# Expert weights of a mixture-of-experts layer loaded in their order of use from pair 2 on

**Profiler page.** How to read it: one execution, slowest core, us unless ns; L and a number is a source line. 1 busy time by engine, 2 the same in 40 slices (tenths; PEclk the granted TensorE clock), 3 DMA queues, 4 the chain that set the end, 5 groups by cost and what they waited for, 6 DMA issues and landing times.

```text
span 619.3 us, 7373 instructions
## 1 busy us (share of the span) xinstructions
PE 586.5 (95%) x2498; PEld 243.2 (39%) x2498; DVE 152.3 (25%) x349; ACT 130.6 (21%) x351; POOL 88.4 (14%) x81
## 2 busy tenths in 40 slices
PE   6999889899999999999989898999999999999997
PEld 3454454644333433333333333343333333332445
DVE  1064963530312121120211111112112021111222
ACT  2039246334020201202020202020120202020131
POOL 4024521020210101101010101010110101000410
PEclk9999989999999999999999999999999999999999
DMA  9999936679999999999999999899999999999701
GB/s 333 297 232 364 422 137 247 234 275 390 380 421 421 422 419 422 421 421 422 419 423 419 422 420 423 359 402 420 421 420 420 422 420 422 420 422 423 320 17 51
DMA packets 37612, 225.50 MB, mean 364 GB/s; under 512 B 5513, under 2 KB 8145, under 8 KB 13020
## 3 DMA queue, kind: packets, MB, share of 16 engines
q1 hardware_dynamic: 32272, 218.38, 86.9%
q10 hardware_dynamic: 2956, 4.87, 2.6%
q0 software_dynamic: 2368, 2.06, 1.2%
HBM read 229.15 MB, written 2.12 MB: 373 GB/s over the span
## 4 chain that ended last, share of the span: by engine, by line
PE 66%; DMA 27%; DVE 3%; ACT 2%; issue 1%; SPq 1%; POOL 0%; DVEq 0%; ACTq 0%; POOLq 0%
PE bank L752 25%; DMA ring<-in_w_exp_gate 17%; PE bank L766 12%; PE bank L793 6%; PE bank L499 6%; PE bank L871 5%; DMA pg_space<-in_w_exp_down 4%; DMA ring<-in_w_exp_up 4%; PE bank L589 3%; PE bank L735 1%; DMA ring<-in_w_in 1%; PE bank L688 1%; ACT pg_space L951 1%; PE bank L569 1%; PE bank L779 1%; PE bank L726 1%
## 5 line engine op out<-in xcount | busy, mean ns | idle before, releaser
L752 PE MATMUL bank<-ring,wo_space 128*64 128x512 f32 x832 | 202.6, 596 | 12.9 <-DMA ring<-in_w_exp_gate 11.5
L752 PEld LDWEIGHTS bank<-ring,wo_space 128*64 128x64 f32 x832 | 62.9, 137 | 145.6 <-issue 142.5
L793 PE MATMUL bank<-wo_space 128*128 128x512 f32 x128 | 66.9, 627 | 0.0
L1449 DVE TENSOR_TENSOR xs<-xs,bank 128x512 f32<-128x512 f32 x64 | 43.9, 687 | 82.3 <-PE bank L793 82.3
L766 PE MATMUL bank<-ring,wo_space 128*64 128x512 f32 x256 | 56.9, 595 | 0.7 <-issue 0.7
L766 PE MATMUL bank<-pg_space,wo_space 128*64 128x512 f32 x256 | 56.9, 596 | 0.4 <-DMA pg_space<-in_w_exp_down 0.3
L452 POOL TENSOR_TENSOR wo_space<-zero 128x1024 f32<-128x1024 f32 x15 | 28.5, 1897 | 191.5 <-PE bank L735 183.0
L1064 ACT ACTIVATE wo_space<-bank 128x512 f32<-128x512 f32 x16 | 9.6, 597 | 172.3 <-PE bank L752 172.3
L1453 DVE COPY wo_space<-bank 128x512 f32<-128x512 f32 x16 | 11.1, 692 | 136.5 <-PE bank L766 136.5
L499 PE MATMUL bank<-ring,xo_space 128*128 128x512 f32 x96 | 42.9, 596 | 1.7 <-DMA ring<-in_w_in 1.7
L1072 ACT COPY wo_space<-bank 128x512 f32<-128x512 f32 x16 | 9.4, 586 | 139.8 <-PE bank L779 139.8
(11 more groups left out here) (186 smaller groups left out, 469.2 us busy)
## 6 DMA issues: line engine op xcount, KB each, us to landing
ring<-in_w_exp_gate SPq DMA_DIRECT2D x64, 1024.0 KB, 18.8
ring<-in_w_exp_up SPq DMA_DIRECT2D x40, 1024.0 KB, 17.0
ring<-in_w_exp_down SPq DMA_DIRECT2D x32, 1024.0 KB, 20.6
pg_space<-in_w_exp_down SPq DMA_DIRECT2D x32, 1024.0 KB, 23.2
qn_space<-in_w_exp_up SPq DMA_DIRECT2D x8, 1024.0 KB, 21.0
wo_space<-in_w_exp_up SPq DMA_DIRECT2D x8, 1024.0 KB, 18.0
qh_space<-in_w_exp_up SPq DMA_DIRECT2D x8, 1024.0 KB, 18.8
ring<-in_w_in SPq DMA_DIRECT2D x8, 768.0 KB, 12.7
```

The lines of the kernel that those rows point to most:

```text
L752: mm = pe.matmul(bank[e * SLOTS:(e + 1) * SLOTS, 2 + part, :], xTe[:, 4 * half + k, e * SLOTS:(e + 1) * SLOTS], w[e][:, k, :], start=(half ...
L793: pe.matmul(bank[:, 4 * j + n, :], swT[:, j * P:(j + 1) * P], y_sb[:, n * 512:(n + 1) * 512], start=True, stop=True).then_inc(mix_mm, 1)
L1449: V.tensor_tensor(xn, xn, bank[:, 4 * j + n, :], ALU.add).then_inc(mix_added, 1)
```

**Old kernel.**

| | before |
|---|---|
| time, median of 3 runs | 621.07 us (618.99 to 623.28) |
| time of the profiled execution | 621.11 us |
| its span | 619.3 us |
| TensorE matmul busy | 586.5 us (95%) |
| VectorE, ScalarE, GpSimd busy | 152.3, 130.6, 88.4 us |
| moved by DMA | 225.50 MB, mean 364 GB/s |
| chain that ended last | TensorE 66%, DMA 27% |

**Reference program.**

```python
def hier_moe(h, w_rg, b_rg, w_re, b_re, w_g, w_u, w_d):   # h (256, 1024)
    ...                    # each token picks one group of 8 experts, then 2 experts in it
    def run_block(args):
        xb, e = args
        return (jax.nn.silu(xb @ w_g[e]) * (xb @ w_u[e])) @ w_d[e]
    # w_g, w_u (32, 1024, 512), w_d (32, 512, 1024)
    ...
    return jnp.zeros((T, D), h.dtype).at[tok].add(out_buf[dest] * wflat[order][:, None].astype(h.dtype))
```

**Modification.** The loop of four turns (pairs 2 to 9), in which slots 5 to 11 of a pair are asked for ahead of slots 0 to 4, is dropped, and the loop that asks for slots 0 to 11 in order starts at pair 2. The waits, the places and the number of loads stay.

```diff
-    LEAD_TURNS = 4
...
-            with sp.Fori(0, LEAD_TURNS) as turn:
-                pair_loads(turn * 2 + 2, turn * 2 + 2, False)
-                pair_loads(turn * 2 + 3, turn * 2 + 3, True)
-            with sp.Fori(LEAD_TURNS, PAIRS // 2 - 1) as turn:
+            with sp.Fori(0, PAIRS // 2 - 1) as turn:
                 pair_loads(turn * 2 + 2, turn * 2 + 2, False, range(RING))
                 pair_loads(turn * 2 + 3, turn * 2 + 3, True, range(RING))
```

**Estimate beforehand.** The prediction took the loads as the limit, so idle time of the transfer engines after pair 0 counts: 621.1 + 13.8 + 0.9 - 3.2 = 632.6 us, range 628.5 to 636.5.

**After the run.** Slower: a run takes 2.2% more time than it did.

The changed kernel takes 635.51 us (median of 4 runs, 632.73 to 637.64), the kernel before on the same chip 620.03 us (4 runs, 618.92 to 623.28). The ratio is 1.0219, with a 95% interval of 1.0177 to 1.0261. So it is slower, by 11 to 16 us: clearly by more than 1%, while the interval leaves open whether by 2%.

A forecast was written before the change was run, and what follows sets the result against it.

The forecast's parts named there:

- The loads are the limit from pair 2 on, 30.5 us a pair against 27.3 us of TensorE: From pair 2 on, loads take 30.5 us a pair at about 421 GB/s; TensorE waiting for nothing takes 27.3 us.
- 13.8 us of loads that lay ahead of pair 1's reading of slot 0 are lost: Near the start, loads worth 13.8 us, done before 161.4 us in the kernel before, are all lost.
- The dip where the kernel before turns to the order of use, at pair 10, goes, 3.2 us back: At pair 10, removing the idle stretch where the order turns gives back 3.2 us.
- A further gap of 0.9 us until slot 2 is free: Two slots are done by 166.5 us, the next are free at 167.4 us: another 0.9 us lost.
- TensorE waits 11 to 12 us more: After the buffered lead is used up, TensorE waits about 11 to 12 us more in all than before.
- TensorE doesn't starve at once: After the idle stretch near the start, the buffered lead carries TensorE for some pairs before it waits.
- The way to the other side, about 612 us, if the order of use spares the waits of pairs 5 to 9: Waits of pairs 5 to 9 go, giving about 612 us; faster by over 1% got chance 0.04.

**Why the prediction was right, and which terms were off.**

The prediction was 632.6 us, in 628.5 to 636.5; measured were 635.51 us. The direction and the mechanism were right. The rise was put at 11.5 us and was 15.5 us, so the time lies in the upper part of the range. Each pair's weights are 12 slots of 1 MB; slots 0 to 4 have one place in SBUF, slots 5 to 11 two. The main cause of the slowdown is an idle stretch of the transfer engines of about 13 us just after pair 0: in the order of use every load of pair 2 stands behind that of its slot 0, which has one place and must wait until pair 1 has read it. In that stretch the transfers fell from 370 to 91 GB/s. It is shown by adding nothing but that wait to the kernel before, with its old order of loads: 636.86 us against 619.99 us.

- *The loads are the limit from pair 2 on, 30.5 us a pair against 27.3 us of TensorE.* Right. In the changed kernel eight pairs in a row took 30.5 us, with the rate at 421 GB/s (the windows that the prediction names for it have 423 and, with the dip, 378 GB/s), and the 41.5 us after the last slot landed were unchanged.
- *13.8 us of loads that lay ahead of pair 1's reading of slot 0 are lost.* Right in kind, nearly in size: in that stretch of 19.4 us the rate fell from 370 to 91 GB/s, worth 12.9 us.
- *The dip where the kernel before turns to the order of use, at pair 10, goes, 3.2 us back.* Right: 378 became 421 GB/s, 3.1 us.
- *A further gap of 0.9 us until slot 2 is free.* This term was mis-sized. The first 16.8 us after the loads start again ran at 349 GB/s, a loss of 2.9 us. The prediction let the transfers start at full rate at the moment of asking. The windows of one microsecond say otherwise: asked for at 163.37 us, nothing moves before 164 us and 66 GB/s in the first full microsecond, and the rate falls again, to 250 GB/s, when slot 2 is asked for only as slots 0 and 1 end.
- *A term that was missing.* Before the last expert slot had landed, 0.94 MB more of other transfers had been moved than in the kernel before, worth 2.2 us. The four loads of the gate matrix of the last stage are asked for behind that slot, from 571.1 us, 23 us before it landed, so parts of them can be done ahead of its last part. In the kernel before they were asked for as early (23.6 us), so the moment of asking is not the reason. With the order of use from pair 6, 4, 3 and 2 on, 89, 86, 81 and 73 GB/s were left for after the landing, against 96 before; with the wait added to the old order it did not happen (100 GB/s). Why it goes with the order stays open.
- *TensorE waits 11 to 12 us more.* Nearly: 24.7 us for expert weights instead of 14.2 us, 10.5 us more, and another 4.2 us in which the same 1713 matmuls counted as busy for longer, which the prediction did not have. That TensorE doesn't starve at once was right: its first wait for an expert weight ends at about 310 us, some 150 us after the hole. Where the waits lie doesn't show where the loss is made: with the wait alone added to the old order they begin at 190 us.
- *The way to the other side, about 612 us, if the order of use spares the waits of pairs 5 to 9.* It did not. The lack of waits after pair 10 in the kernel before is a lead of loaded slots being spent: from 413.97 us TensorE takes 27.2 us a pair with the transfers at 421 to 423 GB/s, and at 538 us it waits again. With slots 5 to 11 asked for first in pair 2 alone, up to pair 3 and up to pair 5 the kernel took 631.75, 629.17 and 622.85 us: the earlier the turn to the order of use, the larger the hole.

Why the turn costs so much early: with slots 5 to 11 first, up to 19 places can be filled ahead of TensorE; in the order of use the next pair's slot 0 stands in front and only 12 are. At the turn seven loads fewer are let ahead, worth 17.8 us at 2.54 us a slot (an estimate from 30.5 us a pair). Early on the loads are ahead, so the transfer engines stand idle for most of that. Each pair the loads lose about 3.3 us on TensorE (30.5 against the 27.2 us of a pair without waits), and the loss at the turn shrinks about so: 15.8, 12.1, 9.5 and 2.7 us at pair 2, 3, 4 and 6. In the kernel before, pair 6 is the first whose start waits for its load, at 295.54 us; from there the loads are behind, and the turn costs only a dip.

The advice of the Trainium skill, in "DMA: Bandwidth & Descriptors", section "Rules for kernel authors", for overlapping a transfer with compute is to issue the DMA early, compute, and wait on its semaphore late. The runs here agree: in the kernel before, with only its first load of pair 2 held back from 138.91 to 164.05 us, the time went from 619.99 to 636.86 us. What was lost here is transfer time, more than the fixed setup cost that the page names. In its section "Latency and other measured facts" the Trainium skill puts the first byte of a transfer issued like these at about 600 ns. In the trace of the changed kernel the first bytes move between 164.2 and 164.4 us, at least 0.8 us after the issuing instruction begins at 163.37 us and 0.5 us after it ends; the figure of the page fits the second.

**What to carry to other kernels.**

Where the loads are the limit, the time of a change in their order is read from the holes in the transfer rate, not from TensorE's waits. The same hole near 160 us came back as waits from 310 us on in the order of use, and from 190 us on in the old order, and cost as much. In one in-order queue a load whose place isn't free holds up all behind it; ask for what has a second place first while the loads are ahead, and turn to the order of use only once they have fallen behind. Count the places that each order lets be filled ahead: the difference is what can be lost at the turn.

**What the runs showed that was not expected.**

A restart of the transfers after an idle stretch was dearer than the size of the loads says. Windows of the changed kernel, two short ones and then those of one microsecond, after a load asked for at 163.37 us:

```profile
164.10:164.20 0.10, 0.10 (x2) 0.07 (x1) 0.00 (x0) 0.00 (x0) 0.00 (x0) 1.00 0.00 0
164.20:164.40 0.20, 0.20 (x2) 0.12 (x1) 0.00 (x0) 0.00 (x0) 0.00 (x0) 1.00 1.84 205
...
163.00:164.00 1.00, 1.00 (x7) 0.74 (x6) 0.16 (x1) 0.00 (x0) 0.58 (x1) 1.00 0.00 0
164.00:165.00 1.00, 1.00 (x4) 0.38 (x2) 0.24 (x1) 0.00 (x0) 0.16 (x1) 1.00 0.58 66
165.00:166.00 1.00, 1.00 (x6) 0.21 (x6) 0.83 (x2) 0.00 (x0) 0.96 (x1) 1.00 0.81 319
166.00:167.00 1.00, 1.00 (x8) 0.42 (x6) 0.30 (x1) 0.00 (x0) 0.00 (x0) 1.00 1.06 451
...
170.00:171.00 1.00, 1.00 (x5) 0.34 (x6) 0.75 (x2) 0.00 (x0) 0.00 (x0) 1.00 1.14 250
171.00:172.00 1.00, 1.00 (x8) 0.37 (x6) 1.00 (x1) 0.00 (x0) 0.00 (x0) 1.00 0.77 324
```

From 163.37 to 166 us about 1.7 us at full rate are lost. The second dip, to 250 and 324 GB/s, comes as the queue runs empty again: 2.09 MB, slots 0 and 1, have moved by 170 us, and slots 2 and 3 are asked for only from 169.32 us on. With two slots in the queue, from 166 to 169 us, the rate was full. The share of busy time doesn't show the second dip: it reads 1.14 at 250 GB/s. The bytes are the better measure of a hole than the share.
